# Norm factors in PSUM, a different order of the first stage, and the causal key blocks in three runs of slots

### What does this kernel compute?

```python
def rms_norm(x, g):
    y = x * lax.rsqrt(jnp.mean(x * x, axis=-1, keepdims=True) + RMS_EPS)
    return y * g

def hybrid_layer(x, w_in, b_in, sinks, rel_bias, w_br_a, w_br_b, w_out, g_pre, g_post):
    h = rms_norm(x, g_pre)
    z = h @ w_in + b_in
    qa, ka, va, ga, qf, kf, vf, gf, fz, ma, mb = split_columns(z)     # 8 heads of 64
    ya = swa_sink_attention(qa, ka, va, sinks, rel_bias)              # banded, window 128, 2 key/value heads
    ya = ya * silu(ga)
    log_f = log_sigmoid(fz)
    yb = forgetting_attention(qf, kf, vf, log_f)                      # q.k/8 + c_t - c_s, causal, c = cumsum(log_f)
    yb = yb * silu(gf)
    merged = sigmoid(ma) * (ya @ w_br_a) + sigmoid(mb) * (yb @ w_br_b)
    return x + rms_norm(merged @ w_out, g_post)
```

### Which lines change?

- The sums of squares are left in PSUM (two banks by turns), ScalarE roots them there, VectorE inverts them there, and the multiplication by the factor reads it from PSUM; the SBUF tile of factors is gone. The sum is no longer a job of the projections' bank ring.
- Tiles 3 and 4 become pieces of their own (four single-tile pieces at first), each with half a staging buffer and a semaphore of its own. The two first pieces are made high and low in two halves of the width.
- The first eight weight panels have staging places of their own (three in the old ring, one for the last value panel and four for the key panels), so that their loads wait for nothing. Value panel 0 is split to its low part by GpSimd, value panel 2 by VectorE. The load queue is reordered, and the waits for the constants at VectorE's start are moved to where the constants are used.
- The first value job runs its high-weight passes before the low weights are awaited; the order of the steps up to the first keys is written out by hand. The relative bias and the preparation of masks come later.
- The seven slots that belong to A or to B by core are now three sets of 1, 2 and 4 slots: bit i of the core's number says whether set i belongs to A. So each set is one segment (11 segments become 7), and each core's order of blocks is filled to suit.

```diff
@@ -65,8 +65,10 @@
 CHUNKS = [[0, 1, 2], [3, 4, 5, 6], [7, 8, 9, 10], [11, 12, 13, 14], [15, 16]]
 
 
-PIECES = [[0], [1]] + [[t, t + 1] for t in range(3, NB + 1, 2)] + [[2]]
-FIRST = 3
+PIECES = [[0], [1], [3], [4]] + [[t, t + 1] for t in range(5, NB + 1, 2)] + [[2]]
+FIRST = 4
+HALVED = 2
+LO_FIRST = 3
 PW = 2 * P
...
@@ -76,10 +78,12 @@
 
 
 
-UNITS = [("A", 0)] + [("B", s) for s in range(9)] + [("V", s) for s in range(9, NB)]
+SETS = [(9,), (10, 11), (12, 13, 14, 15)]
+SET_OF = {s: i for i, slots in enumerate(SETS) for s in slots}
+UNITS = [("A", 0)] + [("B", s) for s in range(9)] + [("V", s) for i in (1, 2, 0) for s in SETS[i]]
 GROUPS = [range(0, 4), range(4, 8), range(8, 12), range(12, 16), range(16, 17)]
 
-SEGS = [(0, 1), (1, 4), (4, 8), (8, 10)] + [(u, u + 1) for u in range(10, 17)]
+SEGS = [(0, 1), (1, 4), (4, 8), (8, 10), (10, 12), (12, 16), (16, 17)]
 SEGS_OF = [[i for i, (a, b) in enumerate(SEGS) if a in g] for g in GROUPS]
 NSEG = len(SEGS)
...
@@ -122,6 +126,7 @@
 
 
 WST = 3
+OWN_PLACE = 8
 WST_OUT = 4
 RING = 3
...
@@ -204,37 +209,60 @@
                 add(stage)
             add(("evac", j))
             if stage and stage[0] == "ss":
-                job(stage)
-
-
+                add(stage)
+
+
+        def plain(j):
+            self.jobs.append(j)
+            add(("job", j))
+            add(("evac", j))
+
+        first = ("v", 0, 0)
+        self.jobs.append(first)
         square(0)
+        add(("ss", 0))
         split(("v", 0))
-        job(("ss", 0))
         add(("norm", 0))
         split(("v", 1))
+        add(("hilo", 0))
         square(1)
-        add(("hilo", 0))
-        job(("ss", 1))
-        add(("norm", 1))
         split(("v", 2))
         split(("v", 3))
-        self.jobs.append(("v", 0, 0))
-        add(("job", ("v", 0, 0)))
+        add(("job_hi", first))
+        add(("ss", 1))
+        add(("norm", 1))
+        add(("job", first))
+        split(("k", 0))
         add(("hilo", 1))
-        add(("evac", ("v", 0, 0)))
-        split(("k", 0))
-
-        between = [step for step in stages(2) if step] + stages(3)
-        for i, (slot, g) in enumerate([(0, 1), (1, 0), (1, 1)]):
-            job_and_stage(("v", slot, g))
-            split(("k", i + 1))
-            if i == 0:
-                add(("rel",))
-        add(("prepare",))
-        for j in range(PAIRS):
-            job_and_stage(("k", 0, j))
-            if j == 2:
-                split_ahead()
+        add(("evac", first))
+
+
+        split(("k", 1))
+        plain(("v", 0, 1))
+        square(2)
+        plain(("v", 1, 0))
+        square(3)
+        split(("k", 2))
+        split(("k", 3))
+        add(("ss", 2))
+        plain(("v", 1, 1))
+        add(("norm", 2))
+        self.jobs.append(("k", 0, 0))
+        add(("job", ("k", 0, 0)))
+        add(("hilo", 2))
+        add(("evac", ("k", 0, 0)))
+        add(("ss", 3))
+        add(("norm", 3))
+        plain(("k", 0, 1))
+        add(("hilo", 3))
+        square(4)
+        plain(("k", 0, 2))
+        split_ahead()
+        add(("ss", 4))
+        plain(("k", 0, 3))
+        add(("norm", 4))
+        between = [None, ("hilo", 4)]
+        add(("rel",))
         for c in range(1, len(CHUNKS)):
             jobs = [("v", slot_of(t), g) for t in CHUNKS[c] for g in range(2)] + [("k", c, j) for j in range(PAIRS)]
...
@@ -247,6 +275,8 @@
 
                 if c == 1 and i in (0, 4):
                     split_ahead()
+                if c == 1 and i == 1:
+                    add(("prepare",))
                 if i % 4 == 2 and todo[0][0] == "q":
                     own_jobs(1)
...
-        self.pool_panels = [q for q in self.panels if q[0] == "k" or q in (("v", 1), ("v", 2))]
+        self.pool_panels = [q for q in self.panels if q[0] == "k" or q in (("v", 0), ("v", 1), ("v", 3))]
         self.dve_panels = [q for q in self.panels if q not in self.pool_panels]
...
     sq_ch = place("squares", [P, 2, 2, KT, 4 * DH], F32, [hch_at[0]])
+
+    at = [q_at]
+    w_stv = place("w_stage_v3", [P, KT * VP], F32, at)
+    w_stk = place("w_stage_keys", [P, PAIRS, KT * P], F32, [v_at + NB // 2 * H * 2 * DH * 2])
...
 
+        def x_buffer(p):
+            return p // 2 if p < FIRST else p % 2
+
+        def x_columns(p):
+
+            return slice(p % 2 * P, (p % 2 + 1) * P) if p < FIRST else slice(0, piece_width(p))
+
+        def wait_x(eng, p):
+
+            if p < FIRST:
+                eng.wait_ge(x_first[p], 16)
+            else:
+                before = [q for q in range(FIRST, p + 1) if x_buffer(q) == x_buffer(p)]
+                eng.wait_ge(x_loaded[x_buffer(p)], 16 * sum(len(PIECES[q]) for q in before))
+
+        def factor_bank(p):
+            return bank[4 + p % 2]
+
+        def k_halves(p):
...
+            if n < WST:
+                eng.wait_ge(w_loaded[n], 16)
+            elif n < OWN_PLACE:
+                eng.wait_ge(w_own_loaded[n - WST], 16)
+            else:
+                eng.wait_ge(w_loaded[stage_slot(n)], 16 * ((n - OWN_PLACE) // WST + 2))
+
         def w_in_stage(panel):
             if panel[0] == "wout":
                 return w_out_st[:, panel[1] % WST_OUT, :].rearrange("p (k n) -> p k n", n=P)
             w = w_width(panel)
-            return w_st[:, plan.stage_no[panel] % WST, 0:KT * w].rearrange("p (k n) -> p k n", n=w)
+            if panel[0] == "k":
+                return w_stk[:, panel[1], :].rearrange("p (k n) -> p k n", n=P)
+            if panel == ("v", 3):
+                return w_stv[:, :].rearrange("p (k n) -> p k n", n=VP)
+            return w_st[:, stage_slot(plan.stage_no[panel]), 0:KT * w].rearrange("p (k n) -> p k n", n=w)
 
         def w_parts(panel):
...
@@ -685,10 +768,11 @@
                     return
                 panel = plan.staged[n]
 
-                if n >= WST:
-                    wait_split(sp, plan.staged[n - WST])
+                if n >= OWN_PLACE:
+                    wait_split(sp, plan.staged[n - OWN_PLACE if n < OWN_PLACE + WST else n - WST])
                 src = w_v[panel[1]] if panel[0] == "v" else w_p[W_ORDER.index(panel)]
-                sp.dma_start(w_in_stage(panel), src.rearrange("p (k n) -> p k n", k=KT)).then_inc(w_loaded[n % WST], 16)
+                sp.dma_start(w_in_stage(panel), src.rearrange("p (k n) -> p k n", k=KT)
+                             ).then_inc(w_own_loaded[n - WST] if WST <= n < OWN_PLACE else w_loaded[stage_slot(n)], 16)
 
             def load_w_out(k):
 
@@ -708,9 +792,17 @@
             load_x(0)
             sp.dma_start(data[:, :], data_c).then_inc(consts_loaded, 16)
             load_w(0)
+            load_w(1)
             load_x(1)
-            load_w(1)
-            load_w(2)
+            for n in range(2, 6):
+                load_w(n)
+            load_x(2)
+            load_x(3)
+            load_w(6)
+            load_w(7)
+            load_x(4)
+            for n in range(OWN_PLACE, OWN_PLACE + WST):
+                load_w(n)
             sp.dma_start(shp[:, :], shape_c).then_inc(shapes_loaded, 16)
             sp.dma_start(causal[:, :], causal_c).then_inc(shapes_loaded, 16)
...
@@ -923,11 +1010,16 @@
                 if st[0] == "rel":
                     act.wait_ge(rel_mm, 1)
                     act.activation(eb[:, :], sc[0][0:H, 0:NREL], ACT.Copy, scale=SC_L).then_inc(eb_done, 1)
+                elif st[0] == "ss":
+                    p = st[1]
+                    sums_of = factor_bank(p)[:, 0:piece_width(p)]
+                    act.wait_ge(summed, p + 1)
+                    act.activation(sums_of, sums_of, ACT.Sqrt, bias=eps[:, :], scale=1.0 / D).then_inc(rooted, 1)
...
@@ -954,8 +1046,9 @@
                 elif st[0] == "hilo":
                     p = st[1]
                     c, cols = piece_columns(p)
-                    act.wait_ge(normed_h, KT * (p + 1))
-                    act.activation(h_of(c, 0)[:, :, cols], xs[:, p % 2, :, 0:piece_width(p)], ACT.Copy).then_inc(h_hi, 1)
+                    for ks in k_halves(p):
+                        act.wait_ge(normed_h, KT * p + ks.stop)
+                        act.activation(h_of(c, 0)[:, ks, cols], xs[:, x_buffer(p), ks, x_columns(p)], ACT.Copy).then_inc(h_hi, 1)
                 elif st[0] == "evac":
...
@@ -1100,16 +1193,15 @@
                     dve.scalar_tensor_tensor(out=m16[:, 1, d, :], in0=merged[:, d % 2, :], scalar=1.0 / 64,
                                              in1=m16[:, 0, d, :], op0=ALU.mult, op1=ALU.subtract).then_inc(merged_lo, 1)
 
-            dve.wait_ge(consts_loaded, 16)
-            dve.wait_ge(prepared, 4)
             for st in plan.steps:
                 if st[0] == "sq":
                     _, p, i = st
                     dve.wait_ge(squared, tiles_before(p) + i + 1)
-                    if p >= 1 and i == 0:
-
-                        dve.wait_ge(projected, plan.job_no["ss", p - 1] + 1)
-                    dve.tensor_reduce(ssq[:, i * P:(i + 1) * P].rearrange("p (a n) -> p a n", a=2),
```

(128 more changed lines are left out.)

10 lines of the change are left out of this document (4 added, 6 removed).

### Where does the old version spend its time?

How to read it: one execution, slowest core, us unless ns; L and a number is a source line. 1 busy time by engine, 2 the same in 40 slices (tenths; PEclk the granted TensorE clock), 3 DMA queues, 4 the chain that set the end, 5 groups by cost and what they waited for, 6 DMA issues and landing times.

```text
span 418.9 us, 8562 instructions; the slowest of 8 cores (414.2 to 418.9 us)
## 1 busy us (share of the span) xinstructions
PE 373.1 (89%) x3201; PEld 289.2 (69%) x3201; DVE 310.5 (74%) x733; ACT 223.2 (53%) x497; POOL 91.9 (22%) x101
## 2 busy tenths in 40 slices
PE   0079859999999999999999998999998998899994
PEld 0057738855688557884488776989887887786661
DVE  1897898978667936675227467898899898787775
ACT  2455447273735435352226365778786797554633
POOL 0237904050403030042020003222121231100000
PEclk9998969999999999999999999999999999999998
DMA  6668341622131511101040445755445536848102
GB/s 158 203 178 252 116 139 63 203 77 75 54 99 50 152 50 52 30 24 50 0 77 8 140 144 186 237 176 173 158 152 175 166 116 209 295 120 280 55 0 101
DMA packets 31282, 52.30 MB, mean 125 GB/s; under 512 B 1770, under 2 KB 20874, under 8 KB 31242
## 3 DMA queue, kind: packets, MB, share of 16 engines
q1 hardware_dynamic: 31242, 51.76, 39.7%
HBM read 50.47 MB, written 1.28 MB: 124 GB/s over the span
## 4 chain that ended last, share of the span: by engine, by line
PE 79%; DVE 13%; ACT 3%; issue 2%; DMA 2%; SPq 0%; DVEq 0%; ACTq 0%
PE bank L1344 36%; PE bank L1337 21%; PE bank L1317 5%; PE bank L1427 4%; PE bank L1442 4%; PE bank L1380 3%; DVE x_stage L1128 3%; DMA w_stage<-w_v 2%; PE bank L1405 2%; DVE probs_t L1227 2%; DVE w_ring L1120 1%; DVE square_sums L1112 1%; PE bank L1303 1%; PE bank L1341 1%; PE bank L1407 1%
## 5 line engine op out<-in xcount | busy, mean ns | idle before, releaser
L1344 PE MATMUL bank<-h_own,w_ring 128*128 128x256 f16 (+1 forms) x792 | 93.0, 274 | 1.0 <-issue 1.0
L1344 PEld LDWEIGHTS bank<-h_own,w_ring 128*128 128x128 f16 x792 | 76.8, 98 | 12.5 <-issue 1.2
L1337 PE MATMUL bank<-wv,h_chunks 128*128 128x260 f16 x672 | 77.8, 277 | 0.0
L1344 PE MATMUL bank<-h_chunks,wk 128*128 128x512 f16 (+1 forms) x384 | 74.1, 352 | 0.0
L1337 PEld LDWEIGHTS bank<-wv,h_chunks 128*128 128x128 f16 x672 | 66.4, 99 | 10.7 <-issue 0.5
L1120 DVE SCALAR_TENSOR_TENSOR w_ring<-w_stage,w_ring 128x1024 f16<-128x1024 f32 x42 | 54.8, 1304 | 9.4 <-ACT w_ring L953 6.5
L1344 PEld LDWEIGHTS bank<-h_chunks,wk 128*128 128x128 f16 x384 | 37.5, 98 | 34.0
L1056 DVE SCALAR_TENSOR_TENSOR keys<-bank,bias,keys 64x512 f16<-64x512 f32 (+1 forms) x40 | 25.7, 643 | 30.8 <-ACT keys L892 30.1
L892 ACT ACTIVATE keys<-bank,bias 64x512 f16<-64x512 f32 (+1 forms) x40 | 23.9, 598 | 43.4 <-PE bank L1344 43.0
L819 POOL TENSOR_SCALAR w_ring<-w_stage 128x1024 f16<-128x1024 f32 x19 | 20.9, 1102 | 98.0 <-PE bank L1344 98.0
L1128 DVE SCALAR_TENSOR_TENSOR x_stage<-x_stage,data,rms 128x256 f32<-128x256 f32 (+1 forms) x80 | 39.5, 565 | 0.4
(11 more groups left out here) (152 smaller groups left out, 616.0 us busy)
## 6 DMA issues: line engine op xcount, KB each, us to landing
w_stage<-w_p SPq DMA_DIRECT2D x46, 512.0 KB, 3.6
x_stage<-x_tiles SPq DMA_DIRECT2D x17, 512.0 KB, 5.3
c_row<-forget_c SPq DMA_DIRECT2D x8, 576.0 KB, 4.9
w_out_stage<-w_p SPq DMA_DIRECT2D x8, 512.0 KB, 6.2
c_row<-forget_c SPq DMA_DIRECT2D x8, 448.0 KB, 4.8
w_stage<-w_v SPq DMA_DIRECT2D x4, 520.0 KB, 9.6
x_own<-x_own SPq DMA_DIRECT2D x1, 1024.0 KB, 11.9
out<-result_rows SPq DMA_DIRECT2D x4, 256.0 KB, 2.1
```

The lines of the kernel that those rows point to most:

```text
L1337: ins = pe.matmul(dst[:, 0:2 * VP], h_of(c, a)[:, k, t * P:(t + 1) * P], wv16[:, b, k, 2 * g * VP:2 * (g + 1) * VP], **flags)
L1344: ins = pe.matmul(dst[:, 0:n_cols], w[a][:, k, :], h_of(c, b)[:, k, 0:n_cols], **flags)
```

### How fast was the old version?

| | us |
|---|---|
| median of 3 runs | 421.73 (420.47 to 449.71) |
| profiled execution: span of the slowest core | 418.9 |
| spans of the 8 cores | 414.2 to 418.9 |
| TensorE busy (matmul) | 373.1 (89%) |
| VectorE busy | 310.5 (74%) |
| ScalarE busy | 223.2 (53%) |
| GpSimd busy | 91.9 (22%) |
| DMA, mean over the span | 125 GB/s |

### Did it help?

The kernel now needs 7.2% more time.

| | us |
|---|---|
| before, the two of its four executions that the ratio is taken from | 420.5, 421.7 |
| before, the other two | 448.3, 449.7 |
| after, median of 4 | 451.41 (451.14 to 452.06) |
| ratio | 1.0724, 95% interval 1.0641 to 1.0808 |
| predicted | 408 (400 to 415) |

The ratio can't be understood without one thing: in each of the four executions of the changed kernel two to four pairs of neighbouring cores had a mean granted TensorE clock of only 0.90 to 0.92, and it is set against the two executions of the kernel before that show no such cores (one is known by its time alone).

The account below looks back on a forecast made before the run. TensorE was taken to bound the kernel from about 70 us, mostly waiting before, with those waits on the path. 421.7 - 10.5 (first stage) - 3 (head loop) gave about 408 us, range 400 to 415.

Parts of the forecast that it names:

- the low clock of the first matmuls: At the kernel's start: first matmuls run at a low granted clock as before, 5.10 us for 24.
- The first projection starts 7 us earlier, at 15.5 us: Chain through VectorE to TensorE's first projection: shortened, so it starts at about 15.5 us instead of 22.47.
- 2.5 us of gain: Early multiplications by the factors: the factor in PSUM brings them to the later rate, saving about 2.5 us per piece.
- Smaller pieces and unhindered loads: Ahead of the second chunk's values: most of TensorE's 5.85 us idle time and some small gaps go, 5 us together.
- 10.5 us for the first stage in all: First stage: 7 us earlier start plus 5 us of idle time, less 1 to 2 us, leaves about 10.5 us.
- Early bandwidth and low clock take 1 to 2 us: Early loads and first matmuls: added panels on 226 GB/s bandwidth and a low granted clock cost 1 to 2 us.
- The prediction's strongest rival: Second chunk: front-loaded panels delay its tiles, TensorE waits longer, about 424 us; no own chance, within 2% got 0.13.
- The head loop gives 2.5 to 3 us: Head loop: merged bias steps save at most 0.44 us a head on VectorE, 2.5 to 3 us over 8 heads.

Follow-up runs that it names:

- the two waits mended: Changed kernel with the fifth piece's sum moved behind the second chunk's first value jobs and masks prepared one step earlier: 441.72 us median, 416.27 with no low pair.

### Why was the prediction wrong?

**The main cause of the measured 451.4 us is a granted clock of 0.81.** On four of the eight cores in the profiled execution TensorE ran at 0.81 of its clock from 88 to 248 us; these cores ended at 447.2 to 449.1 us, the four others at 419.6 to 422.4. In a later series the changed kernel's executions without such a core took 423.6 us on average, and those of the kernel before 421.4, so about 28 of the 30 us between 421.7 and 451.4 are the clock, and 2 are the change. In that series (pairs are two neighbouring cores, low means a mean clock below 0.96) 10 of 40 pairs were low in the changed kernel and 17 of 60 in the kernel before, and where none was low the ratio was 1.0048, so on that chip the change didn't bring the clock down. On another chip the kernel before itself took 446.9 to 449.3 us in all of its 8 executions, with 19 of 32 pairs low; the new first stage with the old key order had 15 of 16 low beside it. The changed kernel as it stands did not run there, so whether it meets the low clock more often on some chips stays open. Why all four of its executions in the measured result had low cores, while two of the four of before took 420.5 and 421.7 us, no run explains. The prediction counted the low clock of the first matmuls only, put a long stretch at 0.81 at nothing and had no such case in its range, although its own table had one execution of the kernel before at 449.71 us. That is its first failed step.

The Trainium skill, in "TensorE: Matmul & The Clock Gate", section "Seeing it yourself", tells of a peak-current limiter that takes a die to 13/16 of its clock, 0.8125. The level agrees with the 0.81 of these traces; the reach doesn't, since here cores 0 and 1 kept their clock in the same execution in which cores 2 and 3 of their die lost it.

**The clock aside, the prediction still missed: 423.6 us against 408.** Its steps:

- *The first projection starts 7 us earlier, at 15.5 us.* Right for the core it was read on, 15.58 us against 22.47; on the eight cores it was 4.5 to 7.8 us. The multiplication of the first tile by its factors took 2.16 us instead of 4.95, where 2.5 us of gain were expected. By the Trainium skill, "SBUF — State Buffer", section "SBUF: two separate sides", a VectorE operation with two SBUF inputs contends with a GpSimd operation that reads SBUF for one port pair; the trace agrees, as the factor now comes from PSUM and the eight slices run at 0.27 us each with GpSimd at work. That PSUM is not the faster source in itself shows with GpSimd quiet: eight slices of 256 columns took 3.26 us with the factor in SBUF and 3.22 us with it in PSUM. What failed is that the whole head start was counted as gain: on core 0 4.5 us at the first projection were 3.3 us at the first key job (34.12 against 37.37 us).
- *Smaller pieces and unhindered loads give back most of the 5.85 us idle ahead of the second chunk, and small gaps, 5 us together.* This is the step that failed, the clock aside. The idle time became 8.32 and 6.09 us. It was taken for a matter of loads and sizes; it is first a matter of order. The fifth piece's sum was placed in TensorE's program ahead of the last key job of the first chunk and the first value jobs of the second, which therefore stood still with all their operands there; and the masks' preparation was placed in GpSimd's program behind a 4.07 us low part, so that the next squares waited for it 8.62 us. Both orders can be read in the diff. By 56 us the head start was gone (values of the second chunk at 56.16 us against 55.15), and the second wait came on top, with a granted clock of 0.50 behind it (48 value matmuls took 6.43 us from 79.36 us, where 48 took 5.48 us at full clock). With the new first stage and the old key order the kernel cost 7 to 8 us (slowest core 455.6 against 447.5 us, each execution with low cores). Moving only the masks' preparation in the kernel before cost 6.3 us (453.8 against 447.5). Moving both steps of the changed kernel brought its only execution at full clock to 416.3 us, and with the fourth and fifth pieces' low parts on VectorE as well it took 413.0 us, 2.0% under the kernel before. The place of the sum was not tried by itself.
- *10.5 us for the first stage in all.* Too large even with the order mended. With both steps moved, cores at full clock ended at 412.3 us on average, against 413.6 us with the key sets alone in the same series: 1.3 us for the new first stage. The second chunk's values then began at 43.90 us on core 0 (before: 55.15), but the low part of tiles 5 and 6, at the end of a chain through VectorE, ScalarE and GpSimd, was ready at 65.8 us (before: 69.6), only 3.8 us earlier, and TensorE waited 7.7 us for it.
- *Early bandwidth and low clock take 1 to 2 us.* DMA wasn't what TensorE waited for in either idle time. The prediction's strongest rival, tiles of the second chunk delayed by the panels loaded first, gave 424 us, near the 423.6 at full clock, by luck: the trace doesn't show that mechanism.
- *The head loop gives 2.5 to 3 us.* Right, and slightly too small: with the key sets alone the kernel gained 3.5 us (444.3 against 447.5, ratio 0.9922). The bias steps on VectorE show it, 8 single-unit ones per score buffer instead of 32.

So at full clock some 3.5 us were won in the head loop and, as the whole lost 2 us, about 6 lost in the first stage (7 to 8 when it was changed alone), where 10.5 us won were forecast.

What sets the low clock off stays open. In the five kernels traced with a low core it fell to 0.81 while TensorE was fully busy, after an idle time at whose end the clock stood at 0.50 and then came back to 1.00: near 64 us with the first stage of before (idle until 55.5), near 75 us with the two waits mended (idle until 65.8 to 66.6), near 87 us in the three with the late masks (idle until 77.6 to 79.3). But the longer idle time of the changed kernel, up to 50.7 us, was followed by full clock until the next one. And in three other executions two or four cores averaged 0.81 to 0.83 over their whole span, so there the low clock did not wait for such a moment. Mending the waits was followed by fewer low pairs (6 of 24 against 19 of 32 beside it; 5 of 32 against 17 of 60), but the late masks alone (12 of 24) didn't raise their number, and with 5.1 us of idle time left it still came. A kernel with no such idle time at all was not tried.

### What carries over to other kernels?

- Each engine here worked through its program in order (the key job at 51.70 us ran only behind the sum at 50.69), so a sum or a mask that is not yet due must stand behind the jobs that don't need it: with two misplaced steps a first projection 4.5 to 7.8 us earlier ended in a first stage 6 to 8 us longer. Where a diff writes an order by hand, follow each wait to what stands behind it in the same engine's program before counting any gain.
- On a program of eight cores compare cores at like clock before reading a ratio. Here a ratio of 1.072 was 1.005 once both kernels had run by turns and executions at full clock were compared, and the times of before already held the second level (449.71 us).
- Merging segments so that each step works on more units pays per step: 3.5 us over eight heads, on cores at full clock (3.4 us) as at the low one.
- A first job that starts earlier is worth only what the last chain it runs into allows: read when each later piece will be ready before counting the head start.

### What did the runs show of the hardware that was not expected?

- The granted clock has a long level at 0.81: 160 to 162 us in the cores looked at (64 to 226, 74 to 236, 88 to 248 us), back at 1.00 with TensorE fully busy still. In one execution of the first stage alone four cores averaged 0.81 over all of their 478 to 481 us. On the second chip many low cores averaged 0.93 to 0.96 and ended at 426 to 433 us, 9 to 14 us after those at full clock; no trace was kept of one, so whether their low stretch was shorter is not shown.
- It comes by pairs of neighbouring cores (0 and 1, 2 and 3, and so on; never one core of a pair alone), not by dies, changes from execution to execution of the same program, and its frequency differed between two series of the same kernel on two chips (19 of 32 pairs, then 17 of 60).
- With the factor in PSUM the multiplication of eight slices took the same 2.15 to 2.16 us in all four single-tile pieces of core 0, with GpSimd busy or not; with the factor in SBUF the like took 4.95 us with GpSimd busy. On 256 columns the eight slices took 7.82 us with the factor in SBUF and GpSimd busy, 3.26 us with GpSimd quiet, and 3.22 us with the factor in PSUM and GpSimd quiet.
